# Order of the score matmuls in dilated attention, and sample attention as a pipeline over sequences

## The diff under test

In `dilated` the scores of the even and the odd heads are issued in turn, pair by pair, in one group of eight; the group waits until both halves of the previous step's scores are masked. The key transposes of the next step and the transposes of the odd heads' probabilities follow after the group. The two kinds write to different PSUM tensors, as before. In `dilated_sample` the key and query transposes of the next sequence are issued between a sequence's scores and its probability transposes, and the next sequence's scores follow the value matmuls; VectorE and ScalarE evacuate the next sequence's keys in the middle of the softmax. The new rows are loaded in two buffers (q and k, v), and the key loads of a sequence wait for the key transposes of two sequences before rather than for its values. No arithmetic changes.

```diff
@@ -757,20 +761,22 @@
                 n = 1 if first else 2
                 if not last:
                     turn_q(t.next)
+                if before:
+                    turn_p(t.prev, 0, before)
                 pe.wait_ge(kT_ready, t.now)
-                for h in range(2):
-                    if before:
-                        turn_p(t.prev, h, before)
-                    pe.wait_ge(masked[h], t.back1)
-                    for j in range(HH):
-                        hd = 2 * j + h
+                pe.wait_ge(masked[0], t.back1)
+                pe.wait_ge(masked[1], t.back1)
+                for j in range(HH):
+                    for h in range(2):
                         lo = h * AD
-                        ins = pe.matmul(s_ps[h][:, j * 2 * P:j * 2 * P + n * P], qT[lo:lo + AD, t.p, hd // 2, :],
-                                        kT[lo:lo + AD, hd // 2, 0:n, :], start=True, stop=True)
-                    ins.then_inc(scored[h], 1)
-                    if h == 0 and not last:
-                        turn_k(t.next)
+                        ins = pe.matmul(s_ps[h][:, j * 2 * P:j * 2 * P + n * P], qT[lo:lo + AD, t.p, j, :],
+                                        kT[lo:lo + AD, j, 0:n, :], start=True, stop=True)
+                        if j == HH - 1:
+                            ins.then_inc(scored[h], 1)
+                if not last:
+                    turn_k(t.next)
                 if before:
+                    turn_p(t.prev, 1, before)
                     weigh_values(t.prev, before)
 
...
+        def sequences(eng, step):
+
+            with eng.Fori(0, DEC_B // 2 - 1) as it:
+                pair = Pair(eng, it)
+                for k in range(2):
+                    step(Turn(pair, k), False)
+            step(at(eng, DEC_B - 2), False)
+            step(at(eng, DEC_B - 1), True)
...
+            def step(t, before):
+                new = Zs[bass.ds(t.t * DEC_T, DEC_T), :]
+                if before:
+                    sp.wait_ge(k_turned[0], t.of(6, -7))
+                sp.dma_start(new_qk[:, t.p, :], new[:, 0:2 * AW]).then_inc(new_loaded[t.p], 16)
+                cached(t, cache_k, k_sb, k_loaded)
+                if before:
+                    sp.wait_ge(o_ready, t.back2)
+                cached(t, cache_v, v_sb, v_loaded)
...
+            def step(t, last):
+                p = t.p
+                if not last:
+                    keys(t.next, range(0, 3))
                 act.wait_ge(max_ready, t.now)
+                act.wait_ge(p_turned, t.back1)
                 act.activation(pr[:, :], sm[:, :], ACT.Exp, bias=stat[:, 1:2], scale=SCALE).then_inc(exps_done, 1)
+                if not last:
+                    keys(t.next, range(3, 6))
                 act.wait_ge(out_ready, t.now)
                 act.wait_ge(out_stored[p], t.dma)
                 act.activation(out[:, p, :], t_ps[1][0:DEC_T, :], ACT.Copy).then_inc(out_taken, 1)
                 act.wait_ge(out_taken, t.now)
                 act.dma_start(OAS[bass.ds(t.t * DEC_T, DEC_T), :], out[:, p, :]).then_inc(out_stored[p], 16)
 
-            all_steps(act, DEC_B, step)
+            keys(at(act, 0), range(6))
+            sequences(act, step)
...
+            def step(t, last):
                 dve.wait_ge(scored, t.now)
                 dve.wait_ge(exps_done, t.back1)
                 dve.tensor_tensor(sm[:, :], s_ps[0:R, 0:NK], bias[:, :], ALU.add).then_inc(masked, 1)
@@ -1383,36 +1420,47 @@
                 dve.tensor_reduce(stat[:, 0:1], sm[:, :], AX.X, ALU.max)
                 dve.drain()
                 dve.tensor_scalar(stat[:, 1:2], stat[:, 0:1], -SCALE, None, ALU.mult).then_inc(max_ready, 1)
+                if not last:
+                    queries(t.next)
+                    keys(t.next, range(0, 3))
                 dve.wait_ge(exps_done, t.now)
                 dve.scalar_tensor_tensor(pr[:, :], pr[:, :], 1.0, mult[:, :], ALU.mult, ALU.mult,
                                          accum_out=stat[:, 2:3]).then_inc(p_ready, 1)
                 dve.drain()
                 dve.reciprocal(stat[:, 3:4], stat[:, 2:3])
+                if not last:
+                    keys(t.next, range(3, 5))
                 dve.wait_ge(p_turned, t.now)
+                dve.wait_ge(o_ready, t.back1)
                 dve.tensor_copy(pT[:, 0:10, :], pT_ps[:, 0:10 * R].rearrange("p (c r) -> p c r", r=R))
                 dve.tensor_copy(pT[0:DEC_T, 10, :], pT_ps[0:DEC_T, 10 * R:11 * R]).then_inc(pT_ready, 1)
                 dve.drain()
                 dve.wait_ge(o_ready, t.now)
+                dve.wait_ge(out_ready, t.back1)
                 dve.scalar_tensor_tensor(o_sb[:, :], o_ps[0:R, :], stat[:, 3:4],
                                          diag[:, :, :].rearrange("r h d -> r (h d)"), ALU.mult, ALU.mult
                                          ).then_inc(o_scaled, 1)
 
-            all_steps(dve, DEC_B, step)
+            queries(at(dve, 0))
+            keys(at(dve, 0), range(5))
+            sequences(dve, step)
...
+            def turn_keys(t):
                 p = t.p
                 pe.wait_ge(new_loaded[p], t.dma)
-                pe.wait_ge(pT_ready, t.back1)
+                pe.wait_ge(pT_ready, t.back2)
                 pe.wait_ge(k_loaded[p], t.dma5)
-                pe.wait_ge(out_taken, t.back1)
+                pe.wait_ge(out_taken, t.back2)
                 for c in range(NTL):
                     half, k = c % 2, c // 2
                     if c < 10:
                         pe.wait_ge(k_taken[half], t.of(6 - half, k - 1))
+                    if c == 8:
+                        pe.wait_ge(q_taken, t.now)
                     if c == 9:
                         pe.wait_ge(k_taken[0], t.of(6, 4))
                     for j in range(4):
@@ -1421,40 +1469,57 @@
                                                ident[:, :])
                         else:
                             ins = pe.transpose(t_ps[half][:, j * P:j * P + DEC_T],
-                                               new[:, p, AW + j * P:AW + (j + 1) * P], ident[0:DEC_T, 0:DEC_T])
+                                               new_qk[:, p, AW + j * P:AW + (j + 1) * P], ident[0:DEC_T, 0:DEC_T])
                     ins.then_inc(k_turned[half], 1)
                     if c == 0:
                         for j in range(4):
-                            ins = pe.transpose(pT_ps[:, j * DEC_T:(j + 1) * DEC_T], new[:, p, j * P:(j + 1) * P],
+                            ins = pe.transpose(pT_ps[:, j * DEC_T:(j + 1) * DEC_T], new_qk[:, p, j * P:(j + 1) * P],
                                                ident[0:DEC_T, 0:DEC_T])
                         ins.then_inc(q_turned, 1)
+
+            def scores(t, part):
+                lo, hi, a, b = ((0, 512, t.of(6, 1), t.of(5, 1)), (512, 1024, t.of(6, 3), t.of(5, 3)),
+                                (1024, NK, t.of(6, 5), t.of(5, 4)))[part]
+                pe.wait_ge(k_taken[0], a)
+                pe.wait_ge(k_taken[1], b)
+                for j in range(4):
+                    ins = pe.matmul(s_ps[0:R, lo:hi], qbd[:, j * R:(j + 1) * R], kT[:, j, lo:hi],
+                                    start=(j == 0), stop=(j == 3))
+                return ins
+
+            def step(t, last):
+                p = t.p
                 pe.wait_ge(q_taken, t.now)
-                pe.wait_ge(masked, t.back1)
-                for lo, hi, a, b in ((0, 512, t.of(6, 1), t.of(5, 1)), (512, 1024, t.of(6, 3), t.of(5, 3)),
-                                     (1024, NK, t.of(6, 5), t.of(5, 4))):
-                    pe.wait_ge(k_taken[0], a)
-                    pe.wait_ge(k_taken[1], b)
-                    for j in range(4):
-                        ins = pe.matmul(s_ps[0:R, lo:hi], qbd[:, j * R:(j + 1) * R], kT[:, j, lo:hi],
-                                        start=(j == 0), stop=(j == 3))
-                ins.then_inc(scored, 1)
+                if not last:
+                    turn_keys(t.next)
                 pe.wait_ge(consts, 1)
                 pe.wait_ge(p_ready, t.now)
                 for c in range(10):
                     pe.transpose(pT_ps[:, c * R:(c + 1) * R], pr[:, c * P:(c + 1) * P], ident[0:R, 0:R])
                 pe.transpose(pT_ps[0:DEC_T, 10 * R:11 * R], pr[:, CT:NK], ident[0:R, 0:R]).then_inc(p_turned, 1)
                 pe.wait_ge(pT_ready, t.now)
-                pe.wait_ge(v_loaded[p], t.dma5)
+                pe.wait_ge(v_loaded[p], t.dma6)
+                pe.wait_ge(o_scaled, t.back1)
                 for c in range(10):
                     pe.matmul(o_ps[0:R, :], pT[:, c, :], v_sb[:, p, c, :], start=(c == 0), stop=False)
-                pe.matmul(o_ps[0:R, :], pT[0:DEC_T, 10, :], new[:, p, 2 * AW:3 * AW], start=False, stop=True
+                pe.matmul(o_ps[0:R, :], pT[0:DEC_T, 10, :], new_v[:, p, :], start=False, stop=True
                           ).then_inc(o_ready, 1)
-
+                if not last:
+                    pe.wait_ge(masked, t.now)
```

(45 more changed lines are left out.)

## The computation

```python
def dilated_prompt(q, k, v):
    for window, dil in ((128, 1), (512, 4), (2048, 16)):
        qs = to_strided(q, dil, padded)                      # blocks of 128 rows taken with stride dil
        ks, vs = with_prev_block(...k), with_prev_block(...v) # this block and the one before: 256 keys
        s = einsum('brnqhd,brnkhd->brnhqk', qs, ks) * A_SCALE
        pr, lse = masked_softmax(s, valid)
        o = einsum('brnhqk,brnkhd->brnqhd', pr, vs)
        ...
    return combine_groups(outs, lses)

def dilated_sample(q, k_ext, v_ext, w_buf):                  # 8 sequences, cache of 2048 rows + 8 new ones
    for window, dil in DILATED_GROUPS:
        idx = w_buf + arange(n_new)[:, None] - dil * j[None, :]
        s = einsum('bthd,btjhd->bthj', q, k_ext[:, idx]) * A_SCALE
        pr, lse = masked_softmax(s, valid)
        outs.append(einsum('bthj,btjhd->bthd', pr, v_ext[:, idx]))
    return combine_groups(outs, lses)
```

## Baseline

| | |
|---|---|
| time, median of 3 runs (lowest to highest) | 11193.59 us (11185.7 to 11209.13) |
| profiled execution, time / span | 11207.04 us / 11205.4 us |
| granted TensorE clock, mean | 0.926 |
| busy, share of the span | PE 86%, PEld 62%, DVE 66%, ACT 41%, POOL 6% |
| stretch 1435 to 2520 us (`dilated`) | PE busy 1024.03 of 1085, PEclk 0.89, DVE 651.05, ACT 551.97 |
| stretch 2957 to 3300 us (steps of `dilated_sample`) | PE busy 254.74 of 343, PEclk 0.80, DVE 83.12, ACT 39.92 |

### Its profile

The page is one execution under the profiler, slowest core; times in us unless marked ns, Lnnn a source line. Parts: engine busy times, 40 slices in busy tenths (PEclk is TensorE's granted clock), DMA queues, the critical chain, the costliest instruction groups (busy, mean ns, idle before and its releaser), DMA issues. The chain is left out here.

```text
span 11205.4 us, 145631 instructions
## 1 busy us (share of the span) xinstructions
PE 9685.9 (86%) x42008; PEld 6994.0 (62%) x42009; DVE 7405.3 (66%) x10643; ACT 4542.1 (41%) x6779; POOL 646.1 (6%) x788
## 2 busy tenths in 40 slices
PE   7989989985667999948999999999999999999800
PEld 5768778874333555536777777777777777777600
DVE  4444456557524556537888888888888888888723
ACT  1223345441111111114556556556556556555400
POOL 0100000001000000000000000000000000000023
PEclk9999989887778999959999999999999999999955
DMA  7321133223332111112233232332332333232256
GB/s 280 111 81 74 67 117 94 87 91 106 117 99 101 65 61 66 46 38 107 96 124 118 97 122 86 131 112 95 131 112 95 131 117 116 106 116 92 94 186 209
DMA packets 322046, 1202.88 MB, mean 107 GB/s; under 512 B 54275, under 2 KB 64742, under 8 KB 282038
## 3 DMA queue, kind: packets, MB, share of 16 engines
q1 hardware_dynamic: 190134, 773.35, 19.8%
q10 hardware_dynamic: 81888, 249.01, 5.9%
q0 software_dynamic: 49952, 179.68, 5.0%
HBM read 2807.51 MB, written 305.42 MB: 278 GB/s over the span
## 5 line engine op out<-in xcount | busy, mean ns | idle before, releaser
L2549 DVE TENSOR_TENSOR ex_w_lo<-ex_w,ex_w_hi 128x1024 fp32r<-128x1024 f32 x1500 | 1770.5, 1223 | 114.3 <-ACT ex_w_hi L2482 55.4
L2482 ACT ACTIVATE ex_w_hi<-ex_w 128x1024 fp32r<-128x1024 f32 x1500 | 1505.5, 1051 | 281.0 <-PE ex_hps L2643 195.1
L2655 PE MATMUL ex_hps<-ex_w,ex_xT 128*128 128x512 f32 x3600 | 1571.2, 593 | 2.2 <-ACT ex_xT_hi L2496 1.6
L2556 DVE TENSOR_TENSOR ex_w_lo<-ex_w,ex_w_hi 128x1024 fp32r<-128x1024 f32 x1192 | 1446.3, 1224 | 125.1 <-ACT ex_w_hi L2490 14.9
L2490 ACT ACTIVATE ex_w_hi<-ex_w 128x1024 fp32r<-128x1024 f32 x1192 | 1266.1, 1062 | 343.4 <-PE ex_hps L2643 271.3
L2655 PEld LDWEIGHTS ex_hps<-ex_w,ex_xT 128*128 128x128 f32 x3600 | 683.5, 190 | 805.2 <-issue 791.9
L2643 PE MATMUL ex_hps<-ex_w_hi,ex_xT_hi 128*128 128x512 f32 x3000 | 939.6, 394 | 0.0
L2643 PE MATMUL ex_hps<-ex_w_hi,ex_xT_lo 128*128 128x512 f32 x3000 | 926.0, 390 | 0.0
L2643 PE MATMUL ex_hps<-ex_w_lo,ex_xT_hi 128*128 128x512 f32 x3000 | 925.2, 390 | 0.0
L2643 PE MATMUL ex_yps<-ex_w_hi,ex_aT_hi 128*128 128x512 f32 x2384 | 747.8, 395 | 0.0
L2643 PE MATMUL ex_yps<-ex_w_lo,ex_aT_hi 128*128 128x512 f32 x2384 | 734.5, 389 | 0.0
(11 more groups left out here) (421 smaller groups left out, 14220.9 us busy)
## 6 DMA issues: line engine op xcount, KB each, us to landing
ex_w<-in_exp_w SPq DMA_DIRECT2D x1296, 1024.0 KB
ex_w<-in_exp_w SPq DMA_DIRECT2D x1288, 512.0 KB
ex_b<-in_exp_b SPq DMA_DIRECT2D x162, 1024.0 KB
slot_rows<-ex_y ACTq DMA_DIRECT2D x162, 512.0 KB, 2.7
ex_b<-in_exp_b SPq DMA_DIRECT2D x161, 512.0 KB
dl_qkv<-z_rows SPq DMA_DIRECT2D x96, 512.0 KB
p_x<-in_x_prompt SPq DMA_DIRECT2D x64, 512.0 KB
out<-in_cache_swa_k SPq DMA_DIRECT2D x8, 4080.0 KB
```

The costliest lines, as they stand in the source:

```text
L2482: act.activation(w_hi[:, u % RING, :], unit1(u), ACT.Copy).then_inc(u1_hi, 1)
L2549: dve.tensor_tensor(w_lo[:, u % RING, :], unit1(u), w_hi[:, u % RING, :], ALU.subtract).then_inc(u1_lo, 1)
L2556: dve.tensor_tensor(w_lo[:, (U1 + k) % RING, :], w2_sb[:, k, :], w_hi[:, (U1 + k) % RING, :], ALU.subtract).then_inc(u2_lo, 1)
L2655: ins = pe.matmul(h_ps[:, c * 512:(c + 1) * 512], xT[:, k, :], w1_sb[:, k, c * 512:(c + 1) * 512], start=(k == 0), stop=False, skip_group_ ...
```

## On the chip

The kernel now needs 1.2% less time.

| | before | after |
|---|---|---|
| time, median | 11201.36 us (11185.7 to 11235.37, 4 runs) | 11074.85 us (11067.29 to 11076.71, 4 runs) |
| ratio, 95% interval | | 0.9882 [0.9858, 0.9906] |
| profiled execution, time / span | 11207.04 / 11205.4 us | 11076.71 / 11074.7 us |
| granted clock, mean | 0.926 | 0.922 |

The account below looks back on a forecast made before the run. The prediction took TensorE to bound the prompt attention and its softmax and key-transpose waits to cost the sample attention time. Savings of 75 and 65 us summed to 140 us, 11,053 us; predicted 11,050 us, range 10,980 to 11,130.

Parts of the forecast that it names:

- the forecast's range: Whole kernel: predicted 11,050 us, range 10,980 to 11,130; faster 0.89, same 0.05, slower 0.06.
- forecast 75: Prompt attention: 0.8 us saved in each of 96 steps, 75 us.
- forecast 65: Sample attention: about 9.5 us saved per sequence, seven times, 65 us.
- The halves overlap: Prompt attention scores: two bursts on alternating row halves shrink to about one, 2.0 us less TensorE work per step.
- TensorE is the bound: Prompt attention: TensorE, busy 1024 of 1085 us in program order, sets the step, 10.33 us at full clock.
- a step of 9.5 us: Prompt attention: 8.4 us if TensorE stayed the bound, but 9.5 us counted because VectorE and ScalarE work arrives late.
- the late copies: Prompt attention: both halves' scores come together, so ScalarE copies behind the odd half's masking and exponentials arrive late.
- the forecast sum: Whole kernel: 75 us from the prompt and 65 us from the sample attention, 140 us, giving 11,053 us.
- the 6.4 us for which TensorE waits for the softmax: Sample attention, per sequence: the next sequence's key transposes, moved into the softmax, hide this 6.4 us TensorE idle time.
- 3 us of smaller waits: Sample attention, per sequence: the moved key transposes also hide some 3 us of smaller waits.
- The fear of the clock: Prompt attention: new waits lower TensorE's granted clock from 0.89, one of two ways to end slower (together 0.06), 11,270 us.
- The forecast price: Prompt attention, if the clock falls or halves do not overlap: a step grows about 1.5 us, 145 us against 65 gained.

Follow-up runs that it names:

- the prompt part alone: The kernel before with only the new prompt attention (`dilated`), the sample attention left old: 11120.69 us, ratio 0.9929 to before.
- the sample part alone: The kernel before with only the sample attention changed, the prompt attention left old: 11145.76 us (8 runs), ratio 0.9944 to before.

## Afterwards

### Why the prediction was right, and where its reasons were not

The result, 126.5 us faster, lies in the forecast's range, and both parts have about the forecast size: the prompt part alone measured 78.9 us (forecast 75), the sample part alone 54.1 us (forecast 65). The forecast's route to the first of them was wrong. The main cause measured in the prompt part is that long stretches of TensorE at half clock are gone, on average 54 of the 66 us by which the stage is shorter; in the sample part it is that TensorE idles 4.7 us per sequence instead of 10.2.

**The halves overlap: right.** The prediction took from the linear attention, where matmuls on lower and upper rows alternate, that eight 256-column score matmuls would take about as long as four. They take 2.00 us at full clock against 1.99 for four before. The Trainium skill (TensorEngine Tiling (Array Packing), Theoretical Speedup) gives a speedup of up to 2 times for a small dimension of at most 64. The trace agrees: the eight went from 3.98 to 2.00 us.

**"TensorE is the bound" and a step of 9.5 us: wrong.** The prediction read TensorE's busy share (1024 of 1085 us) as the limit of every step. It took 2.0 us off a step of 10.33, put about 1 us back because VectorE and ScalarE would run later, and so forecast 0.8 us less in each. The full steps (two key blocks), 74 of the 95 measured, did not shorten: in the first group 10.92 us in the median before and 10.93 after, 10.93 and 11.49 in the mean. Before, they were set by a loop of VectorE and ScalarE: VectorE's step starts only when ScalarE has finished the exponentials of the step before and copied older outputs, an idle time of about 3 us on top of 7.7 us of VectorE work. The prediction named VectorE's work and the late copies, but as a cost that the change would bring, and not as a loop that already stood there. TensorE's chain was 10.33 us, only 0.6 below this, so it looked full. The list of waits of the kernel before (total us, times, longest) held the loop, VectorE waiting for that copy:

```profile
DVE dl_pT L744 <- ACT dl_u L700: 220.1, 72, 3.2
DVE dl_pT L744 <- PE dl_pTps L798: 101.2, 32, 7.1
```

With this one wait moved from the head of VectorE's step to the first write of the tile that it protects, the kernel before takes 10.36 us for a full step, TensorE's chain, and is 55.6 us faster. In the new order the same loop sets the step where the clock is full: with the prompt part alone, the full steps of the first group at full clock still took 10.7 to 10.9 us, and with the wait moved in the changed kernel 8.6 to 9.7. Where the clock falls, as it does all through the first group of the changed kernel, TensorE is no faster than the loop: with the wait moved, such steps still took 10.5 to 12.5 us. The moved wait is worth 74.1 us in the changed kernel, with the clock of the stage up from 0.83 to 0.92.

**Where the prompt gain came from instead.** Averaged over three profiles with the old order (the kernel before twice, and the sample part alone) and two with the new (the changed kernel, and the prompt part alone), the stage is 66 us shorter, in three terms.
- Steps over 13 us, in which TensorE ran at half clock: ten, nine and five in the old order, some 54 us above the mean of the other steps of their kind on average (66, 64 and 32); none in the new one. This is the main term. At half clock TensorE does bind (busy 52.00 of 52.00 us in one such stretch), and a burst of four scores takes 3.78 us there instead of 1.99.
- Short steps, with one key block, in which the other engines have less to do and TensorE's order did bind (VectorE waited 101 us for transposed probabilities from TensorE over the stage, 37 after): 9.5 to 9.6 us on average below 13 us before, 8.0 to 8.1 after, 1.5 us for 21 steps, about 32 us.
- Full steps of up to 13 us: 10.8 us on average before, 11.0 to 11.1 after, 0.27 us for 74 steps, about 20 us lost, mostly in steps of 12.5 us (fifteen in the changed kernel, at a mean clock of 0.73). The work taken from TensorE became idle time (it waits 66 us for VectorE's copy of the turned probabilities, where no such wait stood before), and the granted clock fell from 0.98 to 0.80 in the first group.

That the forecast sum came out is luck: two gains that it had not named replaced one that did not exist. With the scores left in the new place but four even heads before four odd ones, the kernel took 11110.28 us, 35.4 more than the changed one: the alternation itself carries that, and removes the twelve steps over 13 us, wholly or partly at half clock, that this order still has; the single group in its new place carries the rest, about 44 us.

**The sample attention: right in mechanism, the term too large.** A sequence was to lose 9.5 of 42.8 us: the 6.4 us for which TensorE waits for the softmax, and 3 us of smaller waits. From the first mask add to the last it went from 42.5 to 35.1 us on average, 7.4 us, seven times 52. The softmax wait is filled by the next keys' transposes as forecast. But VectorE copies those keys between the pieces of the softmax, so the transposes take 11.2 us where they took 10.1, with one wait of 2.52 us for VectorE. TensorE's idle time therefore fell by 5.5 us per sequence, from 10.2 to 4.7, and not by the 9.5 counted. The other 1.8 us, which the prediction had not named, are the matmuls: they took 30.4 us instead of 32.2 while the granted clock rose from 0.81 to 0.87.

**The fear of the clock: half right.** The prediction named a falling clock as the way to end slower. It fell, 0.89 to 0.83 in the profiles of before and after. The forecast price, 1.5 us more per step, is about what a slow step cost (12.5 against 10.9 us), but only about every third step of the first group paid it, and the loss is the 20 us above in full steps. It did not turn the result, because the long half-clock stretches went at the same time. Why the old order stays at half clock for up to 55 us with TensorE busy throughout, and the new one returns after 3 to 7 us, no run shows; so the cause of the main term stays open.

### What to carry to other kernels

An engine that is 94% busy need not be the one that sets the step: look for the wait that repeats once per step with the same length, and compare its loop with the busy engine's own chain before crediting work taken away. If two chains stand within 6% of each other, shorten both or expect only the difference. Work taken from an engine can come back as idle time and a lower granted clock, so read the clock of the stage beside the busy time. Ask of every wait at the head of a step which tile it protects, and put it right before the first write of that tile.

### What the runs showed of the hardware

Alternating between lower and upper 64 rows overlaps these float32 matmuls almost completely (eight of 256 columns in 2.00 us, where four alone take 1.99), and even two blocks of four, one half after the other, overlap somewhat: 2.96 us against 3.98 for the two separate bursts. What TensorE did around a change of the granted clock was not what its busy share suggests: in the kernel before it was idle for 1.54 of the 6 us up to 1984 us, then the clock fell from 1.00 to 0.50 and stayed there for over 50 us with TensorE busy all of them (52.00 of 52.00 us). In the changed kernel idle pieces as short as 0.83 and 0.87 us, ahead of the odd heads' values, stand before the falls at 1613 and 1623 us, and full clock is back by 1617 and 1631 us.
